# TensorE waits for all six score banks of a pair of heads in front of its first score

**Profiler page.** How to read it: one execution, slowest core, us unless ns; L and a number is a source line. 1 busy time by engine, 2 the same in 40 slices (tenths; PEclk the granted TensorE clock), 3 DMA queues, 4 the chain that set the end, 5 groups by cost and what they waited for, 6 DMA issues and landing times.

```text
span 1778.2 us, 24969 instructions
## 1 busy us (share of the span) xinstructions
PE 1757.3 (99%) x9776; PEld 1416.9 (80%) x9776; DVE 1003.7 (56%) x2115; ACT 827.1 (47%) x1761; POOL 726.1 (41%) x441
## 2 busy tenths in 40 slices
PE   9999999999999999999999999999999999999997
PEld 6787877788988888889776798888877877887676
DVE  4558688563352524354777368764555362567764
ACT  5434455543333323244477345463366353446662
POOL 4534521154686868643312333224332324332122
PEclk9999999999999999999999999999999999999999
DMA  5322320153515151324212332213422323331212
GB/s 170 99 76 72 96 60 25 36 166 96 168 34 178 36 166 48 95 76 107 62 35 74 93 99 72 60 60 86 118 76 64 82 71 91 98 69 39 62 53 72
DMA packets 215416, 148.33 MB, mean 83 GB/s; under 512 B 52017, under 2 KB 197441, under 8 KB 215298
## 3 DMA queue, kind: packets, MB, share of 16 engines
q1 hardware_dynamic: 210976, 137.49, 27.4%
q10 hardware_dynamic: 4322, 9.24, 1.5%
HBM read 144.22 MB, written 2.10 MB: 82 GB/s over the span
## 4 chain that ended last, share of the span: by engine, by line
PE 87%; DVE 8%; ACT 4%; DMA 1%; issue 1%; POOL 0%; SPq 0%; DVEq 0%; ACTq 0%
PE PS L428 23%; PE PS L430 23%; PE PS L429 23%; PE PS L516 6%; PE PS L578 5%; PE PS L602 4%; PE PS L780 1%; ACT X L1184 1%; DVE PS L1675 1%; ACT Wh L1125 1%; DVE X L1678 1%; ACT P L1202 1%; PE PS L1055 1%; DVE PS L1694 1%; PE PS L1034 1%
## 5 line engine op out<-in xcount | busy, mean ns | idle before, releaser
L2327 POOL TENSOR_TENSOR Wl<-Wr,Wh 128x1024 fp32r<-128x1024 f32 (+3 forms) x367 | 599.7, 1653 | 1000.3 <-ACT Wh L1125 1000.1
L428 PE MATMUL PS<-XTl,Wh 128*128 128x512 f32 (+1 forms) x1096 | 413.1, 377 | 1.1 <-DVE KF L1713 0.8
L430 PE MATMUL PS<-XTh,Wh 128*128 128x512 f32 (+1 forms) x1096 | 408.2, 372 | 0.0
L429 PE MATMUL PS<-XTh,Wl 128*128 128x512 f32 (+1 forms) x1096 | 408.1, 372 | 0.0
L1125 ACT CAST Wh<-Wr 128x1024 fp32r<-128x1024 f32 (+5 forms) x274 | 250.2, 931 | 156.6 <-PE PS L430 90.5
L428 PEld LDWEIGHTS PS<-XTl,Wh 128*128 128x128 f32 x1096 | 206.7, 189 | 46.4 <-issue 11.0
L430 PEld LDWEIGHTS PS<-XTh,Wh 128*128 128x128 f32 x1096 | 206.5, 188 | 36.5
L429 PEld LDWEIGHTS PS<-XTh,Wl 128*128 128x128 f32 x1096 | 206.7, 189 | 34.7
L428 PE MATMUL PS<-Wl,XTh 128*128 128x512 f32 (+2 forms) x608 | 227.4, 374 | 3.7 <-DVE XTl L1686 1.9
L430 PE MATMUL PS<-Wh,XTh 128*128 128x512 f32 (+2 forms) x608 | 224.1, 369 | 0.0
L429 PE MATMUL PS<-Wh,XTl 128*128 128x512 f32 (+2 forms) x608 | 223.9, 368 | 0.0
(11 more groups left out here) (350 smaller groups left out, 2736.2 us busy)
## 6 DMA issues: line engine op xcount, KB each, us to landing
Wr<-in_w_in SPq DMA_DIRECT2D x38, 512.0 KB, 3.9
Wr<-in_fox_w_in SPq DMA_DIRECT2D x32, 512.0 KB, 4.3
Wr<-in_w_ffn_gate SPq DMA_DIRECT2D x22, 512.0 KB, 4.1
Wr<-in_w_ffn_up SPq DMA_DIRECT2D x22, 512.0 KB, 4.0
Wr<-in_swa_w_in SPq DMA_DIRECT2D x20, 512.0 KB, 3.9
WP<-in_w_ffn_down SPq DMA_DIRECT2D x9, 1024.0 KB, 9.0
Wr<-in_mla_w_in SPq DMA_DIRECT2D x16, 512.0 KB, 4.3
Wr<-in_mla_w_out SPq DMA_DIRECT2D x16, 512.0 KB, 3.4
```

The costliest lines, as they stand in the source:

```text
L428: pe.matmul(o, l[0], r[1], start=start, stop=False, skip_group_check=again)
L429: pe.matmul(o, l[1], r[0], start=False, stop=False, skip_group_check=again)
L430: return pe.matmul(o, l[0], r[0], start=False, stop=stop, skip_group_check=again)
L2327: ins = raw.tensor_tensor(l[:, cs], r[:, cs], h[:, cs].bitcast(F), sub)
```

**Timings so far.**

- time, median of 3 runs: 1777.81 us (1777.44 to 1778.39)
- profiled execution: time 1779.99 us, span 1778.2 us
- TensorE (PE) busy: 1757.3 us, 99% of the span
- VectorE / ScalarE / GpSimd busy: 1003.7 / 827.1 / 726.1 us
- chain that ended last: PE 87%, DVE 8%, ACT 4% of the span
- scores (L578) on that chain: 5%
- granted TensorE clock, mean: 0.998 of full speed

**Reference program.**

```python
s = jnp.einsum('bqhd,bkhd->bhqk', q_blk, k, preferred_element_type=jnp.float32) * scale
if cum_t is not None:                       # forgetting attention only
    s = s + c_q[..., :, None] - cum_t[:, :, None, :]
s = jnp.where(k_pos[None, :] <= q_pos[:, None], s, NEG_INF_2)
p = jax.nn.softmax(s, axis=-1).astype(v.dtype)
return jnp.einsum('bhqk,bkhd->bqhd', p, v)
```

**Patch.** The waits for `ready` and for the six banks are made once, in front of the loop over the products; the wait inside the loop, which came in front of every product, is gone. The products, their order, their banks and what they signal are the same.

```diff
                 bs = {(u, i): take(("score", s, p, u, i)) for i in (1, 2, 3) for u in range(2)}
                 places = {(u, i): (bs[u, HOST[i]], c0) for u, i, c0 in SCORES}
+                e.wait_ge(*ready)
+                for b in bs.values():
+                    e.wait_ge(*free(b))
                 for n, (operands, order) in enumerate(products):
                     last = {(u, HOST[i]): (u, i) for u, i in order} if n == len(products) - 1 else {}
                     for u, i in order:
                         b, c0 = places[u, i]
                         cols = 128 * (i + 1)
                         ends = last.get((u, HOST[i])) == (u, i)
-                        e.wait_ge(*free(b), *ready)
                         ins = pe.matmul(PS[b][:, c0:c0 + cols], *operands(u, i, cols), start=n == 0 and i != 0, stop=ends)
                         if ends:
                             ins.then_inc(*done(scores_full, s, p, u, HOST[i]))
```

**Estimate beforehand.** TensorE was taken as the bound, busy 1757.3 of 1778.2 us, so new waits reach the end in full. FOX 3.4, NSA 2.3 and MLA 0.6 us summed to 6.3 us: 1784.1 us, range 1780.5 to 1786.5.

**After the run.** The kernel now needs 0.52% more time.

The change made the kernel slower: 1786.96 us (median of 4 runs, 1785.93 to 1790.34) against 1778.10 us of the kernel before beside it, a ratio of 1.0052 with a 95% interval of 1.0034 to 1.0069. The profiled execution took 1787.17 us, its span 1785.4 us. The forecast was 1784.1 us, range 1780.5 to 1786.5.

A forecast was written before the change was run, and what follows sets the result against it.

The forecast's parts named there:

- MLA, 0.6 us forecast: Two latent-attention stages: turn 2 is out at 906.82, before the first score at 906.90; twelve pairs at most 0.05 us each.
- FOX, 3.4 us forecast: Forgetting-attention stage: first scores 0.7 us later in four of six pairs, about 0.9 and 0.15 in two, less 0.5.
- the deduction of 0.5 us: Forgetting-attention stage: 0.5 us taken off the loss for waits inside the products that vanish.
- NSA, 2.3 us forecast: First stage: 0.9 us in one pair for banks of CT; with seven banks, 0.7 for turn 3 and about 0.3 twice.
- The strongest counter-argument: Values and jobs behind the scores start late anyway and absorb the delays; time stays at 1778 us; chance of same 0.14.

**Why the prediction was wrong, though its mechanism was right.**

**The direction and the main cause held.** The forecast said that the change takes no work away and makes the first score of a pair wait until the last of its six banks has been copied out, where before each product waited for its own bank and the last two banks were needed only by the seventh and eighth. Measured: 8.9 us slower. With the wait for the sixth bank alone put in front the kernel took 1784.64 us (6.2 us over before), with the fifth alone 1780.98 us (2.5 us), with the first four alone 1778.99 us (0.5 us, not resolved), with all six 1787.25 us (8.8 us). The loss comes mainly from the two banks that are used last and, having been filled by the transposes just in front, are copied out last. It goes to the end in full because TensorE is busy 99% of the span: 9.12 us summed over the pairs, 8.9 us between the medians.

NSA is the first stage, MLA the two with latent attention, FOX the one with forgetting attention. Pairs are counted from 0 here; pair 2 is the first that has turns in front of its scores, and a pair's time is that from the start of these turns to the start of the product with the values behind its scores. Turns are five groups of transposes, 0 to 4, each in a bank of its own; ScalarE copies out 1 and 3, VectorE 0, 2 and 4. With eight banks in rotation the fifth bank of the scores is that of turn 1 and the sixth that of turn 2; with seven (NSA pairs 3, 5 and 7) the sixth is that of turn 3.

**The sum was too small, 6.3 us for 9.1 us,** and the range (up to 1786.5 us) missed the median of 1786.96 us. The sum also has a slip of 0.1 us: the terms given for NSA (0.9, 0.7 and twice 0.3) make 2.2, not 2.3. By terms:

**MLA, 0.6 us forecast, 2.80 us measured: the step that failed most.** The forecast looked at one pair of one MLA stage, the fourth, found VectorE's copy of turn 2 just in time, and took it for all twelve. In the first pair after the two that fill the pipeline (pair 2), it is a ScalarE copy that is late, that of turn 1, and not the VectorE one: ScalarE first does the last exponentials of the pair before, two casts and another copy. The pair took 7.27 us from turn to value for 6.22 before, in both stages, 2.1 us. With the fifth bank's wait alone in front it took 7.06 us, with the sixth's alone 6.27. The ten other pairs lost 0.07 us each, where at most 0.05 was forecast, and not to the late bank alone: with the waits merged to one for each semaphore and VectorE's carried by the matmul they lost nothing (6.12 us), though the bank was still waited for in front. With 2.8 us for MLA the same sum would have given 8.5 us and 1786.3 us, inside the range.

**FOX, 3.4 us forecast, 4.35 us measured.** Here the single pairs were read nearly right: 0.7 us forecast and 0.76 measured in four, 0.15 and 0.23 in one, 0.9 and 1.08 in one. What failed is the deduction of 0.5 us for waits inside the products that would vanish. The eight products of the first pass took 1.52 us in pairs 3 to 7 before and 1.50 to 1.52 us after: no wait inside them vanished. Pair 2 did lose one (2.16 us before, 1.51 after), but its 0.9 us already leaves that out: its turn 2 was copied out near 1317.8, 1.5 us after its first score began. What the trace of before has of the size deducted is the 0.09 us by which these products are longer in the five other pairs than in the first two pairs of the stage (1.43 us), and that is as large after the change. The rest of the miss, some 0.1 us a pair, is the place of the waits (see below): with one wait for each semaphore and VectorE's carried by the score, FOX lost 3.96 us.

**NSA, 2.3 us forecast, 1.97 us measured.** Pair 3 lost 0.40 us for 0.7 forecast. The forecast held ScalarE's copies where they stood before; in the profile after ScalarE finishes turn 3 at 262.14 with the turn begun at 259.62, 2.52 us later, and before at 262.12 with 259.18, 2.94 us later. Pair 2 had held TensorE up by 0.77 us from one turn to the next, but ScalarE's copy by only 0.35 us, so the copy was less late. Pair 2, whose last bank is one of those that ScalarE copies to CT, lost 0.77 us for 0.9; pairs 5 and 7 lost 0.4 for 0.3.

**The strongest counter-argument, that later waits absorb the delays, failed.** In FOX pair 3 the scores began 0.76 us later after the turn and so did the values, and so in 23 of 24 pairs within 0.03 us. Only FOX pair 2 gave something back: its scores began 1.72 us later and its values 1.08, since the fourth product had waited for its bank before. Whether a weight wait of up to 1.2 us at the start of FOX gives a little back is open: it stood at 1.21 us before, at 0 with all six waits in front, but at 0.94 us with one wait for each semaphore in front (0.61 us with VectorE's carried by the score), which loses nearly as much.

**What remains beside the late banks.** With only the sixth, only the fifth and only the first four waits moved, the largest loss in each pair sums to 7.35 us; all six made 9.12. The other 1.8 us is the waits' number and place: 1.4 us of it went with the two steps that follow, and the 0.4 us left stands in five pairs named behind them. The changed kernel has 25019 instructions for 24969: 50 more that only hold waits, ahead of the first scores. With all banks still waited for in front, but one wait for each semaphore, it has 24969 again, took 1785.91 us, about 1 us less, which the times alone do not resolve, and the pairs lost 8.20 us. With VectorE's wait then carried by the score itself and ScalarE's in the instruction ahead (one execution), ten MLA pairs went from 6.20 to 6.12 us, three NSA pairs from 4.94 to 5.03, and the pairs lost 7.76 us. The 0.4 us left stands in pairs whose late bank is ScalarE's and whose late wait now stands ahead of the score: NSA pairs 3, 5 and 7 lost 0.40 us each and pair 2 of both MLA stages 0.93, where with that wait in the score they had lost 0.31 and 0.84. The Trainium skill says in Perfetto Trace Analysis, section Identifying Dependency Chains, that an instruction that waits on several engines may have EventSemaphore instructions with the further wait conditions put in front of it; the built programs agree: TensorE's EventSemaphore instructions number 263 before and 313 with the change. The forecast had no term for this.

**A reading that would have misled.** In that first MLA pair the trace after puts TensorE's idle 1.07 us down to VectorE's small reciprocal, since that ended last before the start. The runs with one wait alone show that it was the bank that ScalarE copies: this pair lost 0.84 us with only the fifth bank, ScalarE's, waited for in front and 0.05 us with only the sixth, VectorE's.

**What to carry to other kernels.**

Wait for a bank at the first instruction that writes it, in the order in which the banks come free; pulling the waits together costs, at each place, the distance from the engine's natural start to the last copy, and on an engine that is busy 99% of the time, as here, that sum is the loss. When such a distance is estimated, read it for every pair and every copying engine, the first pair after the pipeline fills above all, and count nothing as given back that no row shows as idle. If waits must stand together, wait once for each semaphore at its highest value, and let the matmul itself carry the one that comes last; the two steps took 1.4 us off the 9.1 us here.

**What the runs showed of the hardware that was not expected.**

In these runs a late wait cost TensorE 0.03 to 0.1 us more when it stood in an EventSemaphore instruction ahead of the matmul than when the matmul carried it. With the same two or three waits and only their places exchanged, pairs with a late ScalarE bank took 4.94 and 5.03 us (NSA) and 7.06 and 7.16 us (MLA, first pair), and pairs with a late VectorE bank the other way round, 6.20 and 6.12 us (MLA) and 5.53 and 5.50 us (FOX). In the chain of waits it is the "issue" between the copy and the score: in NSA pair 3 it is 0.04 us with ScalarE's wait in the score and 0.14 us with it in the instruction ahead. The second order of the waits was run once.
